# A state-space group's projection panels in another order, with the norm's sums in a buffer of their own

## The diff under test

The ten panels of a group come as x, z, z, x, x, x, B, C, z, z. The six convolutions, which sat in j = 1 to 6, now sit in j = 1 and 4 to 8. The norm's sum of squares uses `wx0`, a buffer of the chain, because `acc` is now in use by the convolution of B in j = 7. The turns of j = 9 wait for B's convolution first and for C's one step later.

```diff
--- before.py
+++ after.py
@@ -1092,8 +1092,8 @@
         LAT = SEGS[:1]
         N2 = 2
         xpad = (m["xpad0"], m["xpad1"])
-        PANELS = [("x", i) for i in range(GT)] + [("b", 0), ("c", 0)] + [("z", i) for i in range(GT)]
-        CONVS = PANELS[:GT + 2]
+        PANELS = [("x", 0), ("z", 0), ("z", 1)] + [("x", i) for i in range(1, GT)] + [("b", 0), ("c", 0), ("z", 2), ("z", 3)]
+        CONVS = [p for p in PANELS if p[0] != "z"]
         CONV_TILES = (DI + 2 * GROUPS * P) // P
 
         def ss_cols(kind, i, g):
@@ -1264,6 +1264,8 @@
                     if kind == "z":
                         act.activation(m["z"][:, bass.ds(gg % 2, 1), i, :].rearrange("p a t -> p (a t)"),
                                        G[:, before.slot, 0:NLAT], ACT.Silu).then_inc(took[before.slot], 1)
+                        if q is not None and 3 <= j < 7:
+                            pair_decays(2 * (j - 3))
                     else:
                         xp, ct = xpad[ci % 2], conv_tile(kind, i, gg)
                         n = NLAT if kind == "c" else T + 2
@@ -1281,7 +1283,7 @@
                         act.activation(m["acc"][:, 0:n], xp[:, 0:n], ACT.Identity,
                                        bias=m["colA"][:, bass.ds(ct + COL_CB, 1)],
                                        scale=m["colC"][:, bass.ds(ct, 1)]).then_inc(s["xp"], 1)
-                if ss is not None and j == len(CONVS) + 1:
+                if ss is not None and j == PANELS.index(CONVS[-1]) + 2:
                     convolved(len(CONVS) - 1)
                 if q is not None and j == 0:
                     act.wait_ge(s["yout"], 16 * q + 16)
@@ -1426,7 +1428,7 @@
                         dve.wait_ge(s["ya"], GT * q + i_ + 1)
                         dve.tensor_tensor(yb, yb, m["z"][:, bass.ds(q % 2, 1), i_, :].rearrange("p a t -> p (a t)"),
                                           ALU.mult).then_inc(s["yz"], 1)
-                    total = m["acc"][:, 0:NLAT]
+                    total = m["wx0"][:, :]
                     for i_ in range(1, GT):
                         dve.wait_ge(s["ysq"], GT * q + i_ + 1)
                         if i_ > 1:
@@ -1467,7 +1469,7 @@
                 if (j, k) == (8, 1):
                     pe.wait_ge(s["yr"], GT * q + GT)
                     for b in range(LBLK):
-                        ins = pe.matmul(S[:, 0, b:b + 1], block(m["acc"][:, 0:NLAT], b), ones[:, :],
+                        ins = pe.matmul(S[:, 0, b:b + 1], block(m["wx0"][:, :], b), ones[:, :],
                                         start=True, stop=True)
                     ins.then_inc(s["ysum"], 1)
                 if (j, k) == (8, 4):
@@ -1477,12 +1479,13 @@
             if g is not None and j == 9 and k in TURNS:
                 n = TURNS[k]
                 if n == 0:
-                    pe.wait_ge(s["conv"], 6 * g + 6)
+                    pe.wait_ge(s["conv"], 6 * g + 5)
                     pe.wait_ge(s["dtT"], 1)
                     pe.wait_ge(s["ynorm"], g + 1)
                     for b in range(NBLK):
                         ins = pe.transpose(block(PAIR[0], b), block(m["bfm"][:, :], b), ident[:, :])
                 elif n == 1:
+                    pe.wait_ge(s["conv"], 6 * g + 6)
                     for b in range(LBLK):
                         ins = pe.matmul(block(S[:, 2, :], b), block(m["bfm"][:, :], b), block(m["cfm"][:, :], b),
                                         start=True, stop=True)
```

## The program it belongs to

```python
z, xbc, dt = jnp.split(h @ w_in, [SSM_D_INNER, SSM_D_INNER + SSM_CONV_DIM], axis=-1)
xbc = jax.nn.silu(centred_depthwise_conv(xbc, conv_w, conv_b))      # 5 taps over tokens
xs, bm, cm = jnp.split(xbc, [SSM_D_INNER, SSM_D_INNER + gn], axis=-1)
...
yl_f, _ = ssd_chunk_scan(xl, dtl[:, :, 0], a[0], bl, cl, sc_f)
yl_b, _ = ssd_chunk_scan(flip(xl), flip(dtl[:, :, 1]), a[1], flip(bl), flip(cl), sc_b)
...
y = (y_f + y_b + d_skip[:, None] * xs).reshape(bsz, m, SSM_D_INNER) * jax.nn.silu(z)
y = rmsnorm(y.reshape(bsz, m, SSM_GROUPS, SSM_D_INNER // SSM_GROUPS),
            norm_w.reshape(SSM_GROUPS, -1)).reshape(bsz, m, SSM_D_INNER)
return y @ w_out
```

## Where the time went without the edit

| what | value |
|---|---|
| median of 3 runs | 2356.78 us (2351.39 to 2359.17) |
| the profiled execution | 2360.58 us, span 2358.3 us |
| PE, DVE, ACT busy over the span | 91%, 46%, 36% |
| one period of the group loop, 1541 to 1652 us | PE busy 105.79 of 111.00 us, DVE 80.44, ACT 59.42; granted clock 0.94 |
| PE's waits from 1300 to 1850 us (all groups) for the norm's sum of squares (L1470) | 6.8 us in 3 |
| ... for the first weighted x of the chain (L1364), for the states (L1360) | 13.7 us in 4; 5.2 us in 7 |
| ... for the heads' decays (L1515), for the heads' weights (L1528) | 10.9 us in 13; 6.4 us in 4 |

### Its profile

The page is one execution under the profiler, slowest core; times in us unless marked ns, Lnnn a source line. Parts: engine busy times, 40 slices in busy tenths (PEclk is TensorE's granted clock), DMA queues, the critical chain, the costliest instruction groups (busy, mean ns, idle before and its releaser), DMA issues.

```text
span 2358.3 us, 34131 instructions
## 1 busy us (share of the span) xinstructions
PE 2155.7 (91%) x13412; PEld 1918.5 (81%) x13412; DVE 1092.3 (46%) x1596; ACT 844.7 (36%) x1281; POOL 46.6 (2%) x72
## 2 busy tenths in 40 slices
PE   5999998997899999999999599999997598999998
PEld 3888888886789999999999597777774487888887
DVE  5654455556453222222234657667666435333334
ACT  2543334443224331122222344637373324542222
POOL 1000000000000000000000100000000000000000
PEclk8999999998899999999999799999998599999999
DMA  7322221221323332234321121211111232332332
GB/s 283 104 76 78 73 81 55 81 72 54 116 81 107 107 115 66 77 107 128 97 74 48 46 80 37 72 36 44 54 53 36 89 98 70 94 104 89 98 106 73
DMA packets 296564, 198.08 MB, mean 84 GB/s; under 512 B 4900, under 2 KB 288925, under 8 KB 295837
## 3 DMA queue, kind: packets, MB, share of 16 engines
q1 hardware_dynamic: 293965, 180.03, 24.9%
q0 software_dynamic: 2512, 16.80, 1.8%
HBM read 186.32 MB, written 10.49 MB: 83 GB/s over the span
## 4 chain that ended last, share of the span: by engine, by line
PE 76%; issue 8%; DVE 8%; ACT 5%; DMA 1%; POOL 1%; SPq 0%; ACTq 0%; DVEq 0%; POOLq 0%
PE G L281 65%; PE G L385 2%; PE S L1364 1%; PE S L729 1%; DVE hlo L614 1%; ACT e L1253 1%; PE S L703 1%; PE S L1360 1%; ACT whi L266 1%; DVE hn L606 1%; POOL rstd L588 1%; DVE cum L887 1%; PE G L391 1%; DMA xin<-in_ctx_dram 1%; PE S L577 1%
## 5 line engine op out<-in xcount | busy, mean ns | idle before, releaser
L281 PE MATMUL G<-hhi,whi 128*128 128x384 f32 (+2 forms) x2336 | 733.9, 372 | 36.1 <-DVE hlo L614 19.9
L270 DVE TENSOR_TENSOR wlo<-raw,whi 128x1024 fp32r<-128x1024 f32 (+1 forms) x225 | 288.1, 1281 | 869.2 <-ACT whi L266 869.0
L281 PE MATMUL G<-hlo,whi 128*128 128x384 f32 (+2 forms) x2336 | 685.8, 352 | 0.0
L281 PE MATMUL G<-hhi,wlo 128*128 128x384 f32 (+2 forms) x2336 | 685.2, 351 | 0.0
L266 ACT ACTIVATE whi<-raw 128x1024 fp32r<-128x1024 f32 (+1 forms) x225 | 248.8, 1106 | 978.1 <-PE G L281 505.6
L281 PEld LDWEIGHTS G<-hhi,whi 128*128 128x128 f32 x2336 | 427.6, 193 | 103.4 <-issue 45.0
L281 PEld LDWEIGHTS G<-hhi,wlo 128*128 128x128 f32 x2336 | 437.1, 192 | 20.4
L281 PEld LDWEIGHTS G<-hlo,whi 128*128 128x128 f32 x2336 | 437.8, 192 | 17.9
L281 PE MATMUL G<-mhi,whi 128*128 128x384 f32 (+2 forms) x694 | 219.6, 352 | 13.9 <-DVE mlo L1659 13.9
L281 PE MATMUL G<-mlo,whi 128*128 128x384 f32 (+2 forms) x694 | 218.6, 351 | 0.0
L281 PE MATMUL G<-mhi,wlo 128*128 128x384 f32 (+2 forms) x694 | 218.5, 351 | 0.0
(11 more groups left out here) (259 smaller groups left out, 1904.0 us busy)
## 6 DMA issues: line engine op xcount, KB each, us to landing
raw<-in_ffn_w_in_dram SPq DMA_DIRECT2D x88, 512.0 KB, 3.6
raw<-in_ffn_w_out_dram SPq DMA_DIRECT2D x32, 704.0 KB, 4.3
raw<-in_ssm_w_in_dram SPq DMA_DIRECT2D x41, 512.0 KB, 3.7
raw<-in_hg_w_in_dram SPq DMA_DIRECT2D x40, 512.0 KB, 3.8
adaw<-in_ada_w_dram SPq DMA_DIRECT2D x20, 1024.0 KB, 6.3
adaf<-in_ada_w_dram SPq DMA_DIRECT2D x20, 1024.0 KB, 5.1
ada<-in_ada_w_dram SPq DMA_DIRECT2D x4, 2048.0 KB, 13.3
raw<-in_ssm_w_out_dram SPq DMA_DIRECT2D x16, 512.0 KB, 3.2
```

The costliest lines, as they stand in the source:

```text
L270: dve.tensor_tensor(wlo[pn.slot][:, 0:kt, :], raw[pn.slot][:, 0:kt, :], f32(whi[pn.slot][:, 0:kt, :]), ALU.subtract).then_inc(s["lo"], 1)
L281: ins = pe.matmul(G[:, tl.slot, g0:g0 + n], w[pn.slot][:, k, :], r[:, k_base + k, t0:t0 + n], start=(first and k == 0 and i == 0), stop=(l ...
```

## On the chip

The edit cost 1.4% of the run time.

The changed kernel takes 2390.24 us (median of 4 runs, 2387.45 to 2394.65) against 2357.98 us beside it. The ratio is 1.0145, with a 95% interval from 1.0121 to 1.0169: slower by about 32 us. A second measurement on another occasion gave 1.0145 again (1.0118 to 1.0171).

The account below looks back on a forecast made before the run. TensorE was taken to bound the group loop. Per period, 5.2 + 4.0 - 1.5 = 7.7 us plus some 0.5 us gave about 8.2 us, three times 24 us: 2380 us, between 2364 and 2395 us.

Parts of the forecast that it names:

- Nothing bought by moving work: Group loop: TensorE is busy 105.79 of 111.00 us a period, so moving work wins back at most 5.2 us idle.
- The waits in the heads: Heads: longer panels over them make waits vanish, a gain of 1.5 us a period.
- The stall before the transposes: j = 7: ScalarE's work and B's four taps delay the last head's sum; TensorE stands 5.2 us longer a period.
- The later norm: j = 8: the mean comes 5 us later, about 1 us of slack; TensorE loses 4 us a period.
- The state chain: First panels: taps leave j = 2 and 3, but shorter z panels cover less of TensorE; nothing expected either way.
- The clock: Group loop: blocks at the lower clock after the new stalls cost some 0.5 us a period.

## Afterwards

### Why the prediction was right

**The main cause.** A group's tail (last head's sum, transposes, gate, squares, norm) is one serial chain through VectorE, ScalarE and TensorE, and the new order puts the convolutions of B and C in the same two panels, ahead of the tail's links in VectorE's fixed order. In the changed kernel TensorE idles for 6.1 us a period before the transposes, where it did not wait before, and reaches the norm's spread 3.4 us later after the sum of squares. With nothing changed but VectorE's order, the tail first and the late taps behind it, the loop's three periods took 367.14 us, against 390.57 us in the changed kernel and 367.97 us in the kernel before; the whole kernel went from 1.0145 to 1.0028 times the time of before. Of the 23.4 us, 13.5 were waits (43.7 to 30.2 us) and 9.6 were TensorE's busy time for the same work (345.52 to 335.94 us).

The Trainium skill, page "PSUM — Partial Sum Buffer", section "Engine vs sequencer instructions", says that the queues of ScalarE, VectorE and GpSimd are strict FIFO. The trace agrees: the last head's addition, whose product ended at 1512.5 us (1511.40 + 1.10), ran at 1519.54, directly behind four taps of 4.52 us.

**Nothing bought by moving work.** The prediction held that TensorE bounds the loop and that only its idle time could be won. TensorE does bound the loop, but the idle time was misread: 5.2 us came from a stretch of 111.00 us that is not a whole period, and over whole periods of 122 to 124 us TensorE idled for 8.8 us each (busy for 341.52 of 367.97 us in three; after the change for 345.52 of 390.57). Nor is its busy time fixed: the same work took 335.94 us with the tail put first. The waits in the heads did shrink under the longer panels: 1.5 us a period were forecast, 2.5 were measured (8.9 to 1.3 us in three).

**The stall before the transposes.** Forecast were 5.2 us from the lengths of ScalarE's and VectorE's work for B. The step from the last head's product to the transposes grew from 3.48 to 8.61 us in the first period, by 5.1. From the weights' split to the end of the head's sum the forecast was 10.35 us and the trace has 10.34 (1519.96 - 1509.62); the parts missed by up to 0.4 us both ways (copies of 0.91 us for 1.2, taps of 4.52 for 4.1), and that they cancel so well is luck. TensorE ran out of work at 1513.94 us, just as B's first product began (1513.93), so the wait is that product, the taps and the sum. With B's and C's convolutions 8 columns wide the wait fell from 6.1 to 2.3 us, and the product and the taps, now 2.0 us instead of 5.6, still made up most of it.

Ahead of B's product ScalarE also loads the table for the last x's Silu. The Trainium skill, page "ScalarE: Activation LUTs", section "What ACT_TABLE_LOAD costs", gives about 1283 ns for the load and a further 1380 ns for a drain. The trace agrees with the first: the load took 1.28 us, from 1511.52 to 1512.80 us. It shows no drain here: the copies before the load ended at 1511.50 and the next function started at 1512.81, and the measurement decides.

**The later norm.** Forecast were 4.0 us, because the mean of squares comes later; the step from the sum of squares to the spread grew from 3.63 to 7.03 us, by 3.4. The mean itself came 4.6 us later behind the weights' split (2.24 to 6.85 us), so the slack was 1.2 us, about the 1 us assumed. Only 1.6 of the 3.4 us are idle time; in the rest TensorE multiplied at the lower clock, 0.63 us for a product of 512 columns against 0.39.

**The state chain.** The chain of states in the first three panels was expected to bring nothing either way. It cost 4.2 us of waits in three periods, because the shorter z panels cover less of VectorE's work: a wait of 1.04 us for a weighted x once a period, and 0.2 us twice for the states. With an x panel put back at j = 1 the wait of 1.04 us was gone, and one of the two others.

**The clock.** Forecast were 0.5 us a period for blocks at the lower clock; TensorE's busy time grew by 4.0 us in three periods, 1.3 each.

**What was missed.** The sum, 8.2 us a period or 24.6 in three, put as 24, was for the loop, which lost 22.6. That it came so close owes something to misses that offset each other: the heads gained 1.0 us a period more and the norm cost 0.6 less, while the chain cost 1.4 that no term had. A further 4.1 us were lost before the loop, and no term stood for them. In group 0 TensorE multiplies panel j = 1 and then waits for the time steps' preparation. A z panel there covers less of that wait, which grew from 17.6 to 20.5 us. With x put back at j = 1 the wait was 17.6 us again and 2.9 of the 4.1 us came back. Another 0.8 us is a new wait of group 0 for the Silu of C. The forecast of 2380 us fell 10 us short of the measured 2390.24. The missing term is 4.1 us of that. The sum started from 2356 us, and the kernel before took 2357.98 beside the changed one. Another 2.6 us lie ahead of the first changed instruction, where two traces of the same changed kernel differ by 3.2 us.

### What to carry to other kernels

Moving work to even out an engine's load is no gain where it lands ahead of a serial chain in that engine's order. Ask of each place not how busy the engine is there (VectorE was busy for 83 of 123 us) but who waits for the next instruction behind it. If the order of the panels is to be changed, the order within the panels has to be chosen again: the chain first, then the work that only the next panel needs. Here that got the loop back to its old length, and not below it. And a panel that stands over a long wait once, before the loop, has a price of its own when a shorter one takes its place.

### What the runs showed that was not expected

Idle time alone does not account for the losses. The kernel with the last head's sum moved up waited only 2.2 us less in the tails of three groups, but its loop was 9.9 us shorter, because TensorE did the same work in 337.69 us and not in 345.52. In the changed kernel a wait of 6.1 us ended at 1520.0 us, and the transposes behind it took 3.57 us at a granted clock of 0.67 in the 5 us that follow; in the kernel with the sum moved up, with no wait ahead of them, they took 1.91 us at 1.00. With B's and C's convolutions 8 columns wide, after a wait of only 2.45 us, they took 3.63 us. From 1530 to 1540 us, after a wait of 1.9 us and with one of 1.6 us to come, the changed kernel had 0.51 and 0.50, the lower of the two levels. The kernel with the whole tail first had TensorE busy for 335.94 us in the loop, less than the 341.52 us of before, at a mean clock of 0.97: that, and not fewer waits (30.2 us against 25.4), brought it level with the kernel before. The clock fell after some short waits and not after others, and the runs do not settle which.
